# Decay differences clamped by ScalarE straight from PSUM, and the V1 projection moved ahead of the Gram products

## The chip, the cores and the metric

One Trainium2 chip, all eight cores, each running the same program on its own window of tokens. The metric is the device time of the slowest core, in microseconds. A core has TensorE (PE, matmuls, results into PSUM), VectorE (DVE), ScalarE (ACT), GpSimd (POOL) and the SyncE queue (SP), which here issues every DMA in program order.

## The reference, cut to what matters

A two-layer diffusion backbone. Layer 0 has a chunked gated DeltaNet beside a short convolution; the change lies in the preparation of the DeltaNet, per chunk of 64 tokens and head:

```python
gc = cumsum(g)                                    # log decays
decay = exp(where(tri, gc[:, None] - gc[None, :], -inf))
m = where(strict, (beta * k) @ k.T * decay, 0)    # a unit lower triangular system (I + m)
attn = where(tri, q @ k.T * decay, 0)
u, w = solve(I + m, beta * v), solve(I + m, beta * k * exp(gc))
```

q, k and v are `silu(dwconv3(h @ w_in))`, k and q then normalised. Beside it `mod = silu(cond) @ w_ada + b_ada` gives the shifts, scales and gates of both layers from a 1024 x 12288 matrix.

## The kernel before, in words

Layer 0's preparation handles four tiles of 128 tokens and four heads; "b" counts five batches (the own tile in two directions, three other tiles in one). Every engine runs one instruction list written out by hand, strictly in order, and waits on semaphores. PSUM has 8 banks; `plan_banks` hands six of them out in turn, and bank reuse is a wait (`emptied`).

The work around the change, in order:

- PE makes the running sums (`sums`), spreads them over rows with five groups of matmuls into banks `("R", b)` (L675), transposes k (`("kT", i)`) and multiplies it with itself (`("gram", i)`, L686).
- DVE (`differences`, L1467 to L1472) takes R minus the column `gc5`, cuts it at zero upwards (`xsys`) and, for b < 2, downwards (`attn`); ACT (`decay`) takes the exponentials; POOL multiplies by beta; ACT evicts kT; `system` on DVE multiplies decays and Gram products into `mdiag` and `mcross`.
- Then the triangular systems are inverted by levels. In a level PE runs three groups, `z`, `dx`, `t`, of five batches each. ACT copies z and t out, DVE subtracts dx into `ysys`, POOL masks the next `gsys`. In the gaps PE runs the projections listed in `FILL` (V1, V2, V3, q, cg, hx, bg, gate); the pair (level, gap) says after which group.
- Each projection of v goes PE (`values`, L627), ACT's middle tap (L974), DVE's convolution (`kv_conv`, L1384 to L1397), ACT's silu. `early` and `late` in DVE's list say before or after which level's `ysys` a convolution stands.

The matrix `w_ada` comes as 96 blocks of 0.5 MiB. `ada(n)` on DVE multiplies the next n blocks with `cond` (L1346); the counts per place are `ADA_GRAM`, `ADA_LEVEL`, `ADA_LAST` and others. The blocks have eight slots: SP issues block n only when block n - 8 has been consumed (L490). In the same queue, at the block counts of `ADA_AT_WEIGHTS` (28, 48, 57, 66, 71, 78, 85), stand pairs of 1 MiB projection weights (L497), each waiting for the projection whose slot it takes: after block 47 comes cg, which waits for V3 to be done. Blocks are numbered from 0. After the last level come `uw` and `A` products (L767), the scan over states and the output projection, then two ConvFFN layers.

Of the kernel before, what the change touches and what calls it, by code (L numbers as in the profile page):

```python
# [65 lines left out]
for _l in range(2):  # L66
# [5 lines left out]
    if _l == 0:  # L72
# [4 lines left out]
SPLIT_AT = {u: i for i, u in enumerate(SPLIT_UNITS)}  # L77


FILL = {(0, 2): (("V1", 0), ("V1", 1)),  # L80
# [4 lines left out]
        (5, 0): (("bg", 1),), (5, 1): (("gate", 0),), (5, 2): (("gate", 1),)}  # L85
JOIN_ORDER = (2, 3, 4, 0, 1)
ROW_NAMES = ("gate1_0", "gate2_0", "scale_1", "shift_1", "gate1_1", "gate2_1", "final")
# [91 lines left out]

USES = plan_banks()  # L180

ADA_KEYS, ADA_CONV, ADA_GATES, ADA_DECAY, ADA_GRAM, ADA_LEVEL = 6, 1, 1, 1, 4, (4, 9, 9, 9, 9, 9)
ADA_LAST, ADA_CHAIN, ADA_OWN = 8, 1, 3
ADA_AT_WEIGHTS = (28, 48, 57, 66, 71, 78, 85)

ADA_ORDER = [i for half in range(2) for s in (0, KD) for i in range(s + 4 * half, s + 4 * half + 4)] + list(range(2 * KD, ADA_BLOCKS))
# [22 lines left out]
def build(nc, t):  # L209
    ctx = ExitStack()  # L210
    with ctx:
# [3 lines left out]
        def sem(name):  # L215
            return ctx.enter_context(nc.semaphore(name))
# [150 lines left out]
        def gate_buf(*shape):  # L367
            nonlocal g_at
            n = int(np.prod(shape))
            v = gates[:, g_at:g_at + n]  # L370
            g_at += n
            if len(shape) == 2:
                return v.rearrange("p (a b) -> p a b", a=shape[0])
            if len(shape) == 3:
                return v.rearrange("p (a b c) -> p a b c", a=shape[0], b=shape[1])
            return v
# [11 lines left out]
        eto = gate_buf(2, NH)  # L388
        ekgh = gate_buf(OTHERS, 2, NH)
        ssk = gate_buf(TILES, NH)  # L390
        gc5 = sums[:, 0:20].rearrange("p (b h) -> p b h", b=NBATCH)
        tot5 = sums[:, 20:40].rearrange("p (b h) -> p b h", b=NBATCH)
        gl6 = sums[:, 40:64].rearrange("p (t a h) -> p t a h", t=OTHERS, a=2)
# [21 lines left out]
        s_ga, s_gd = sem("gate_steps_scalar"), sem("gate_steps_vector")  # L415
        s_gsum = sem("gate_exps")
        s_rk, s_qsq = sem("k_rsqrt"), sem("q_squares")
        s_dif, s_dec = sem("decay_differences"), sem("decays")
        s_cut = sem("decay_differences_below_zero")
        s_w = sem("decays_times_beta")  # L420
        s_m, s_at, s_atm = sem("systems_ready"), sem("attn_products"), sem("attn_ready")
        s_yd = sem("inverse_diagonals_placed")
# [133 lines left out]
        def _(pe):  # L556
# [102 lines left out]
            pe.wait_ge(s_silu, NH)  # L659
            for i in range(TILES):  # L660
                transposed(("kt", i), [kvf[:, h, P * i:P * (i + 1)] for h in range(NH)])

            out = begin("sums")
            pe.wait_ge(s_gd, 2)
# [14 lines left out]
            for i in range(TILES):  # L679
                pe.wait_ge(*emptied(("kt", i)))  # L680
                transposed(("kT", i), [ktok[:, i, h] for h in range(NH)])
            for i in range(TILES):
                pe.wait_ge(*emptied(("kT", i)))
                out = begin(("gram", i))
                for h in range(NH):
                    last = nc.tensor.matmul(out[:, P * h:P * (h + 1)], kT[:, i, h], kT[:, i, h], start=True, stop=True)  # L686
                end(("gram", i), last)
# [244 lines left out]
        def _(act):  # L932
# [82 lines left out]
            nc.scalar.activation(ekg, ekg, ACT.Exp).then_inc(s_gsum, 1)  # L1015

            def decay(b):
                act.wait_ge(s_dif, b + 1)
                nc.scalar.activation(xsys[:, b], xsys[:, b], ACT.Exp, scale=-1.0).then_inc(s_dec, 1)
                if b < 2:  # L1020
                    nc.scalar.activation(attn[:, b], attn[:, b], ACT.Exp).then_inc(s_dec, 1)
            for b in range(NBATCH):
                decay(b)
            for i in range(TILES):
                act.wait_ge(*filled(("kT", i)))
                nc.scalar.activation(kT[:, i], heads(bank_of(("kT", i))), ACT.Copy).then_inc(read_sem(("kT", i)), 1)
            nc.scalar.preload_act_table_set(SILU)
            kv_silu(NH)

# [18 lines left out]
                    nc.scalar.activation(sgate, heads(bank_of("gate")), ACT.Silu).then_inc(read_sem("gate"), 1)  # L1048

            side("V1")  # L1050
            for l in range(1, LEVELS):
                for b in JOIN_ORDER if l == LEVELS - 1 else range(NBATCH):
                    act.wait_ge(*filled(("z", l, b)))
                    nc.scalar.activation(zsys[:, b], half_heads(bank_of(("z", l, b))), ACT.Copy)\
                        .then_inc(read_sem(("z", l, b)), 1)
                if l == 1:
                    side("V2")
                    kv_silu(NH + 1)
                elif l == 2:
                    side("V3")  # L1060
                    kv_silu(NH + 2)
                elif l == 3:
                    side("vt")
                elif l == 4:
                    side("qss")
                elif l == 5:
                    side("bg")
                for b in range(NBATCH) if l < LEVELS - 1 else ():
                    act.wait_ge(*filled(("t", l, b)))
                    nc.scalar.activation(tsys[:, b], half_heads(bank_of(("t", l, b))), ACT.Copy)\  # L1070
                        .then_inc(read_sem(("t", l, b)), 1)
                if l == 2:
                    kv_silu(2 * NH - 1)
                elif l == 3:
                    act.wait_ge(s_conv, 2 * NH + 1)
                    nc.scalar.activation(qf[:], qf[:], ACT.Silu).then_inc(s_silu, 1)
                    act.wait_ge(s_silu, 2 * NH + 1)
                    nc.scalar.activation(extra[:, 0:512], qf[:].rearrange("p h e -> p (h e)"), ACT.Square).then_inc(s_qsq, 1)
                    nc.scalar.preload_act_table_set(LN_EXP)
                    side("cg")  # L1080
                for b in range(NBATCH) if l == IN_HALF - 1 else ():
                    act.wait_ge(*emptied(("dx", l, b)))
                    for s in range(2):
                        r = slice(HALF * s, HALF * (s + 1))
                        last = nc.scalar.activation(xsys[r, b, :, r], ysys[r, b], ACT.Copy)
                    last.then_inc(s_yd, 1)
                if l == IN_HALF - 1:
                    side("gate")
# [136 lines left out]
        def _(pool):  # L1225
# [13 lines left out]
            pool.wait_ge(s_xcol, TILES)  # L1239

            for b in range(NBATCH):
                pool.wait_ge(s_dec, 2 * b + 1 if b < 2 else b + 3)
                nc.gpsimd.tensor_tensor(xsys[:, b], xsys[:, b], along(beta5[:, b]), ALU.mult).then_inc(s_w, 1)

            for l in range(IN_HALF):
# [75 lines left out]
        def _(dve):  # L1321
# [131 lines left out]
            V.tensor_copy(sums, ready("sums")[:, 0:64]).then_inc(read_sem("sums"), 1)  # L1453
            dve.wait_ge(*emptied("sums"))
            dve.sem_inc(s_gd, 1)
            V.tensor_tensor(ekg, tot5, gc5, ALU.subtract).then_inc(s_gd, 1)
            dve.wait_ge(s_gsum, 4)
            own.tick(V.tensor_tensor(nbe, beta5, egc, ALU.mult))
# [3 lines left out]

            V.tensor_scalar(nbe[:, 0:2], nbe[:, 0:2], -1.0, None, ALU.mult).then_inc(s_gd, 1)

            def differences(b):
                r = heads(ready(("R", b)))
                V.tensor_tensor(xsys[:, b], r, along(gc5[:, b]), ALU.subtract).then_inc(read_sem(("R", b)), 1)  # L1467
                dve.wait_ge(*emptied(("R", b)))
                if b < 2:
                    V.tensor_scalar(attn[:, b], xsys[:, b], 0.0, None, ALU.min).then_inc(s_cut, 1)  # L1470
                    dve.wait_ge(s_cut, b + 1)
                V.tensor_scalar(xsys[:, b], xsys[:, b], 0.0, None, ALU.max).then_inc(s_dif, 1)  # L1472

            for b in range(NBATCH):
                differences(b)
            kv_conv(NH)
            ada(ADA_GRAM)

            sides = (slice(0, HALF), slice(HALF, P))
# [17 lines left out]
            def side(n):  # L1497
# [13 lines left out]
                elif n == "q":  # L1511
                    p = heads(ready("q"))
                    for h in range(NH):
                        own.tick(V.tensor_scalar(qf[:, h], p[:, h], tap_qkv[:, 1, h:h + 1], None, ALU.mult))
                    own.sync()
                    own_conv(qf, p, tap_qkv, 0, read_sem("q"))
                    dve.wait_ge(*emptied("q"))
                    dve.sem_inc(s_conv, 1)
                elif n == "kq":
                    p = heads(ready("kq"))  # L1520
                    for d in range(2):
                        dve.wait_ge(s_dec, 2 * d + 2)
                        V.tensor_tensor(attn[:, d], p, attn[:, d], ALU.mult).then_inc(s_at, 1)
                    dve.wait_ge(s_at, 2)
                    dve.sem_inc(read_sem("kq"), 1)
                elif n == "bg":
                    dve.wait_ge(*emptied("bg"))
                    own.sync()
                    V.tensor_tensor(yT[:, NH:], yT[:, NH:], bgf[:], ALU.mult).then_inc(s_yb, 1)
                elif n == "gate":  # L1530
                    dve.wait_ge(*emptied("gate"))
                    own.tick(V.tensor_tensor(sgate, sgate, every(col("o_norm")), ALU.mult))

            early = {1: ("V1",), 3: ("q",), 4: ("kq",)}
            late = {1: ("V2",), 2: ("V3",), 4: ("hx",), 5: ("bg",)}
            for l in range(LEVELS):
                for n in early.get(l, ()):
                    side(n)
# [327 lines left out]
```

## Time and profile before

| | us |
|---|---|
| median of 3 runs | 564.59 (564.58 to 582.47) |
| profiled execution, its own time | 564.78 |
| span of its slowest core, core 2 | 562.9 |
| spans of the other cores | 555.4 to 562.8 |
| busy: PE, DVE, ACT, POOL | 479.9, 371.1, 234.7, 83.7 |

The span runs from the first to the last instruction of the slowest core; 1.9 us of the execution's time lie outside it. Busy shares are averages over stages with different limits, so each stage is read for itself.

### The profile page before, as it was taken

To read this page: it belongs to the slowest core of one execution; us is meant where nothing else is said; L and a number is where in the kernel's file an instruction comes from. 1 tells how busy PE (TensorE), PEld (TensorE's weight loads), DVE (VectorE), ACT (ScalarE), POOL (GpSimd) and SP (SyncE) were. 2 spreads that over 40 slices of the span, in tenths; PEclk is the share of its full clock that TensorE was granted. 3 is DMA by queue.
4 is the path that set the end of the run, shared out by engine and by line. 5 is a ranking of instruction groups with operands and counts; after the bars stand their busy time and mean duration, and the time that the engine had idled before them with its cause. 6 is when DMAs were issued, how large, how long until landed. Compare 5 with 4: busy or idle time off the path is not lost.

```text
span 562.9 us, 8325 instructions; the slowest of 8 cores (555.4 to 562.9 us)
## 1 busy us (share of the span) xinstructions
PE 479.9 (85%) x3188; PEld 336.3 (60%) x3188; DVE 371.1 (66%) x627; ACT 234.7 (42%) x402; POOL 83.7 (15%) x70
## 2 busy tenths in 40 slices
PE   7267998589996989729995899999995599999994
PEld 2233338546696987627962676676654386676761
DVE  3564578994878779878776758575427557656624
ACT  4422146401432411606136655645434646746422
POOL 0000000442412287044401000102100000100000
PEclk9978997759999899869998799999997799999998
DMA  7999996403499999999339999998885259999800
GB/s 202 338 309 303 342 339 239 148 25 128 151 281 314 340 345 308 332 351 334 133 123 318 324 333 346 326 337 303 302 284 195 76 184 318 342 340 313 295 1 37
DMA packets 28125, 145.75 MB, mean 259 GB/s; under 512 B 3123, under 2 KB 3123, under 8 KB 17204
## 3 DMA queue, kind: packets, MB, share of 16 engines
q1 hardware_dynamic: 28086, 145.22, 76.9%
q8 instruction: 26, 0.43, 0.3%
q14 instruction: 13, 0.11, 0.1%
HBM read 144.16 MB, written 1.05 MB: 258 GB/s over the span
## 4 chain that ended last, share of the span: by engine, by line
PE 57%; DMA 17%; DVE 16%; ACT 4%; issue 3%; POOL 1%; SPq 1%; DVEq 0%; POOLq 0%; ACTq 0%
PE ps L894 13%; DMA ada_ring<-in_w_rows 12%; DVE junk L1346 9%; PE ps L868 8%; PE ps L870 7%; PE ps L869 7%; PE ps L627 4%; DMA ada_more<-in_w_rows 3%; PE ps L611 3%; PE ps L579 2%; PE ps L785 2%; DMA ring<-in_w_ffn 1%; PE ps L619 1%; PE ps L767 1%; PE ps L728 1%
## 5 line engine op out<-in xcount | busy, mean ns | idle before, releaser
L1640 DVE TENSOR_TENSOR w_lo<-ring,w_hi 128x2048 fp32r<-128x2048 f32 x44 | 98.9, 2288 | 24.8 <-ACT w_hi L1143 24.8
L1346 DVE SCALAR_TENSOR_TENSOR junk<-ada_ring,cond 128x1024 bf16<-128x1024 f32 x56 | 72.8, 1300 | 33.0 <-DMA ada_ring<-in_w_rows 30.3
L1143 ACT ACTIVATE w_hi<-ring 128x2048 fp32r<-128x2048 f32 x44 | 81.5, 1900 | 4.5 <-DMA ring<-in_w_ffn 2.8
L868 PE MATMUL ps<-w_hi,h_hi 128*128 128x512 f32 x176 | 76.9, 437 | 6.0 <-DVE h_lo L1658 6.0
L894 PE MATMUL ps<-ring,hid 128*128 128x512 f32 x176 | 78.8, 592 | 0.0
L870 PE MATMUL ps<-w_hi,h_lo 128*128 128x512 f32 x176 | 70.4, 400 | 0.0
L869 PE MATMUL ps<-w_lo,h_hi 128*128 128x512 f32 x176 | 70.4, 400 | 0.0
L1346 DVE SCALAR_TENSOR_TENSOR junk<-ada_more,cond 128x1024 bf16<-128x1024 f32 x40 | 57.4, 1434 | 10.1 <-DMA ada_more<-in_w_rows 6.9
L894 PEld LDWEIGHTS ps<-ring,hid 128*128 128x128 f32 x176 | 32.3, 190 | 35.4 <-issue 35.3
L1669 DVE SCALAR_TENSOR_TENSOR convd<-ps,cols,convd 128x127 f32<-128x127 f32 x44 | 13.3, 345 | 52.9 <-ACT convd L1195 52.9
L868 PEld LDWEIGHTS ps<-w_hi,h_hi 128*128 128x128 f32 x176 | 34.3, 195 | 17.9 <-issue 10.0
L869 PEld LDWEIGHTS ps<-w_lo,h_hi 128*128 128x128 f32 x176 | 34.3, 195 | 10.0 <-issue 3.3
L1187 ACT ACTIVATE gusb<-ps 128x512 f32<-128x512 f32 x22 | 13.1, 596 | 64.7 <-PE ps L870 64.7
L611 PE MATMUL ps<-hT,mix_ring 128*128 128x512 f32 x64 | 31.2, 647 | 10.1 <-DMA mix_ring<-in_w_mix 7.2
L870 PEld LDWEIGHTS ps<-w_hi,h_lo 128*128 128x128 f32 x176 | 34.2, 194 | 7.6
L1255 POOL TENSOR_TENSOR gsys<-mdiag,lmask 128x256 f32<-128x256 f32 x30 | 26.2, 895 | 45.7 <-PE ps L728 32.1
L627 PE MATMUL ps<-hT,mix_ring 128*128 128x512 f32 x64 | 31.7, 647 | 0.0
L637 PE MATMUL ps<-hT,mix_ring 128*128 128x128 f32 x256 | 31.3, 281 | 0.0
L637 PEld LDWEIGHTS ps<-hT,mix_ring 128*128 128x128 f32 x256 | 29.8, 195 | 0.5
L611 PEld LDWEIGHTS ps<-hT,mix_ring 128*128 128x128 f32 x64 | 13.1, 210 | 26.9 <-issue 26.9
L1070 ACT ACTIVATE tsys<-ps 128x256 f32<-128x256 f32 x25 | 9.4, 384 | 41.7 <-PE ps L728 40.8
L974 ACT ACTIVATE kvf<-ps,cols 128x512 f32<-128x512 f32 x8 | 5.5, 683 | 46.3 <-PE ps L627 36.9
(239 smaller groups left out, 699.5 us busy)
## 6 DMA issues: line engine op xcount, KB each, us to landing
ring<-in_w_ffn SPq DMA_DIRECT2D x67, 1024.0 KB, 8.8
ada_ring<-in_w_rows SPq DMA_DIRECT2D x56, 512.0 KB, 11.8
ada_more<-in_w_rows SPq DMA_DIRECT2D x40, 512.0 KB, 13.7
mix_ring<-in_w_mix SPq DMA_DIRECT2D x18, 1024.0 KB, 13.6
x_in<-in_x SPq DMA_DIRECT2D x3, 512.0 KB, 9.4
const<-in_const SPq DMA_DIRECT2D x1, 704.0 KB, 15.0
x<-in_x SPq DMA_DIRECT2D x1, 512.0 KB, 4.7
state<-in_state SPq DMA_DIRECT2D x1, 512.0 KB, 11.4
```

The source lines that it names most:

```text
L611: last = nc.tensor.matmul(outs[h], w[:, k % 4, P * h:P * (h + 1)], hT[:, k], start=k == 0, stop=k == KD - 1)
L627: last = nc.tensor.matmul(out, w[:, k % 4, P * h:P * (h + 1)], hT[:, k], start=k == 0, stop=k == KD - 1)
L637: last = nc.tensor.matmul(out[:, P * h:P * (h + 1)], w[k // 4][:, k % 4, P * h:P * (h + 1)], hT[:, k, 0:P], start=k == 0, stop=k == KD - 1)
L868: nc.tensor.matmul(out, hi, w_high, start=first, stop=False)
L869: nc.tensor.matmul(out, hi, w_low, start=False, stop=False)
L870: return nc.tensor.matmul(out, lo, w_high, start=False, stop=stop)
L894: last = nc.tensor.matmul(out, hid[:, j % 3, f], w[:, f, 512 * i:512 * (i + 1)], start=j == 0 and f == 0, stop=j == GROUPS - 1 and f == 1)
L1143: nc.scalar.activation(w_hi[:, HI_ORDER[v % HI_SLOTS]], ring[:, i % FFN_SLOTS], ACT.Copy).then_inc(s_whi, 1)
L1255: nc.gpsimd.tensor_tensor(gsys[:, b], mdiag[:, b], every(lmask[:, IN_HALF * b + l], n=NH, m=HALF), ALU.mult)\
L1346: V.scalar_tensor_tensor(out=junk[:], in0=block, scalar=1.0, in1=cond[:], op0=ALU.mult, op1=ALU.mult, accum_out=mod[:, b:b + 1]).then_inc( ...
L1640: V.tensor_tensor(w_lo[:, i % FFN_SLOTS], ring[:, i % FFN_SLOTS], w_hi[:, HI_ORDER[v % HI_SLOTS]].bitcast(F32), ALU.subtract).then_inc(s_w ...
L1669: own.tick(V.scalar_tensor_tensor(out=c[:, f, 1:], in0=p[:, f, 0:P - 1], scalar=tap_ffn[:, layer, 0, 2 * j + f:2 * j + f + 1], in1=c[:, f, ...
```

## The change

`differences` goes from DVE. ACT's `decay` now reads each R bank per head: Relu with the bias column `ngc5` (the negated sums, one new small DVE instruction) into `xsys`, and for b < 2 Relu of the negated input with bias `gc5` into `attn`; the `attn` exponentials stand behind all five batches. DVE copies kT in ACT's place, behind the first v convolution. V1's two halves leave level 0's gap for places ahead of `sums` and ahead of the Gram products; the rest of `FILL` moves up. On ACT the second v silu stands ahead of level 1's copies. On DVE V3's convolution stands in level 1, q's in level 2. One ada block moves from the Gram place to the last place.

```diff
-FILL = {(0, 2): (("V1", 0), ("V1", 1)),
-        (1, 0): (("V2", 0),), (1, 1): (("V2", 1),), (1, 2): (("V3", 0),),
-        (2, 0): (("V3", 1),), (2, 1): (("q", 0),), (2, 2): (("q", 1),),
-        (3, 0): (("vt", 0),), (3, 1): (("cg", 0),), (3, 2): (("cg", 1),),
-        (4, 0): (("kq", 0), ("qss", 0), ("hx", 0)), (4, 1): (("hx", 1),), (4, 2): (("bg", 0),),
+FILL = {(0, 2): (("V2", 0),),
+        (1, 0): (("V2", 1),), (1, 1): (("V3", 0),), (1, 2): (("V3", 1),),
+        (2, 0): (("q", 0),), (2, 1): (("q", 1),), (2, 2): (("vt", 0),),
+        (3, 0): (("cg", 0),), (3, 1): (("cg", 1),), (3, 2): (("kq", 0), ("qss", 0)),
+        (4, 0): (("hx", 0),), (4, 1): (("hx", 1),), (4, 2): (("bg", 0),),
...
-... ADA_GRAM ... = ... 4 ...        ADA_LAST ... = 8 ...
+... ADA_GRAM ... = ... 3 ...        ADA_LAST ... = 9 ...
@@ PE @@
             for i in range(TILES):
                 transposed(("kt", i), ...)
+            values(1, 0)
...
             for i in range(TILES):
                 pe.wait_ge(*emptied(("kt", i)))
                 transposed(("kT", i), [ktok[:, i, h] for h in range(NH)])
+            values(1, 1)
@@ ACT @@
             def decay(b):
-                act.wait_ge(s_dif, b + 1)
+                n = ("R", b)
+                act.wait_ge(*filled(n))
+                for h in range(NH):
+                    p = heads(bank_of(n))[:, h]
+                    last = nc.scalar.activation(xsys[:, b, h], p, ACT.Relu, bias=ngc5[:, b, h:h + 1])
+                    if b < 2:
+                        last = nc.scalar.activation(attn[:, b, h], p, ACT.Relu, bias=gc5[:, b, h:h + 1], scale=-1.0)
+                last.then_inc(read_sem(n), 1)
+                act.wait_ge(*emptied(n))
                 nc.scalar.activation(xsys[:, b], xsys[:, b], ACT.Exp, scale=-1.0).then_inc(s_dec, 1)
-                if b < 2:
-                    nc.scalar.activation(attn[:, b], attn[:, b], ACT.Exp).then_inc(s_dec, 1)
...
-            for i in range(TILES):
-                act.wait_ge(*filled(("kT", i)))
-                nc.scalar.activation(kT[:, i], heads(bank_of(("kT", i))), ACT.Copy).then_inc(read_sem(("kT", i)), 1)
+            for b in range(2):
+                nc.scalar.activation(attn[:, b], attn[:, b], ACT.Exp, scale=-1.0).then_inc(s_adec, 1)
             nc.scalar.preload_act_table_set(SILU)
             kv_silu(NH)
...
             side("V1")
+            kv_silu(NH + 1)
             for l in range(1, LEVELS):
+                if l == 3:
+                    side("vt")
...
                 if l == 1:
                     side("V2")
-                    kv_silu(NH + 1)
@@ DVE @@
+            V.tensor_scalar(ngc5, gc5, -1.0, None, ALU.mult).then_inc(s_ngc, 1)
...
-            for b in range(NBATCH):
-                differences(b)
             kv_conv(NH)
+            for i in range(TILES):
+                n = ("kT", i)
+                V.tensor_copy(kT[:, i], heads(ready(n))).then_inc(read_sem(n), 1)
             ada(ADA_GRAM)
...
-            early = {1: ("V1",), 3: ("q",), 4: ("kq",)}
-            late = {1: ("V2",), 2: ("V3",), 4: ("hx",), 5: ("bg",)}
+            early = {1: ("V1",), 4: ("kq",)}
+            late = {1: ("V2", "V3"), 2: ("q",), 4: ("hx",), 5: ("bg",)}
```

ACT's tap of V3 (`side("V3")`) stays where it was, behind level 2's z copies.

## Rows read from the trace of the kernel before

**Rows 1.** The chain of waits, 84 to 310 us: start, length (us), engine, tile, line.

```profile
119.57 9.70 PE ps L627 x16
...
144.57 1.24 DVE junk L1346 x2
...
156.76 13.34 DMA ada_ring<-in_w_rows
...
225.13 17.64 DMA ada_more<-in_w_rows
...
251.67 6.85 PE ps L767 x24
```

**Rows 2.** Windows of the trace, all engines: stretch, busy times, granted clock, DMA share, GB/s.

```profile
102.00:104.00 2.00, 1.41 (x6) 1.41 (x7) 1.89 (x5) 2.00 (x5) 1.28 (x2) 0.50 0.00 0
...
124.00:126.00 2.00, 2.00 (x5) 0.87 (x4) 1.85 (x3) 0.00 (x0) 0.45 (x1) 0.79 0.41 66
...
134.00:144.00 10.00, 10.00 (x173) 6.67 (x171) 3.76 (x11) 2.41 (x6) 0.00 (x0) 1.00 0.01 2
...
154.00:155.00 1.00, 1.00 (x42) 1.00 (x39) 0.92 (x2) 0.95 (x2) 1.00 (x1) 1.00 0.25 98
...
157.00:158.00 1.00, 1.00 (x11) 1.00 (x10) 1.00 (x3) 0.00 (x0) 0.00 (x0) 1.00 1.07 377
...
230.00:250.00 20.00, 10.11 (x206) 7.57 (x202) 13.55 (x23) 8.44 (x20) 5.99 (x4) 0.84 1.01 344
```

**Rows 3.** Timeline of the DMA queue's issues (SP), 60 to 300 us: start, length.

```profile
145.82 4.62 SPq L490 DMA_DIRECT2D ada_more<-in_w_rows  x4
...
153.74 0.80 SPq L497 DMA_DIRECT2D mix_ring<-in_w_mix  x2
```

**Rows 4.** Timeline of VectorE, 76 to 300 us: start, length, line, operands, wait before it.

```profile
94.12 0.69 DVE L1467 TENSOR_TENSOR xsys<-ps,gates 128x512 f32<-128x512 f32 x1
...
101.31 0.15 DVE L1384 TENSOR_TENSOR diag<-ps,cols 128x7 f32<-128x7 f32 x1
...
103.55 1.22 DVE L1346 SCALAR_TENSOR_TENSOR junk<-ada_more,cond 128x1024 bf16<-128x1024 f32 x1
...
108.71 0.41 DVE L1487 TENSOR_TENSOR mdiag<-ps,xsys 64x256 f32<-64x256 f32 x1
...
117.16 0.48 DVE L1488 SCALAR_TENSOR_TENSOR mcross<-ps,cols,xsys 64x256 f32<-64x256 f32 x1
...
122.71 1.21 DVE L1346 SCALAR_TENSOR_TENSOR junk<-ada_ring,cond 128x1024 bf16<-128x1024 f32 x1
...
142.32 0.17 DVE L1384 TENSOR_TENSOR diag<-ps,cols 128x7 f32<-128x7 f32 x1 [3.99 <-ACT kvf L974]
...
246.20 1.87 DVE L1346 SCALAR_TENSOR_TENSOR junk<-ada_ring,cond 128x1024 bf16<-128x1024 f32 x1
...
248.00 4.41 DVE L1547 TENSOR_SCALAR xsys<-ps 64x256 f32<-64x256 f32 x10
```

**Rows 5.** Timeline of TensorE, 60 to 150 us.

```profile
86.91 1.91 PE L666 MATMUL ps<-gates,const 128*128 128x4 f32 x10 [1.78 <-DVE gates L1443]
...
102.59 6.30 PE L686 MATMUL ps<-kT 128*128 128x128 f32 x32 [3.25 <-ACT kT L1026]
...
129.20 2.55 PE L728 MATMUL ps<-ysys,gsys 64*64 64x64 f32 x80
...
131.68 3.70 PE L627 MATMUL ps<-hT,mix_ring 128*128 128x512 f32 x8
```

**Rows 6.** Timeline of ScalarE, 76 to 300 us.

```profile
93.43 0.20 ACT L1015 ACTIVATE gates<-gates 128x20 f32<-128x20 f32 x1
...
95.77 0.63 ACT L1019 ACTIVATE xsys<-xsys 128x512 f32<-128x512 f32 x1 [2.13 <-DVE xsys L1472]
...
104.02 1.28 ACT L1027 ACT_TABLE_LOAD   x1
...
280.23 2.18 ACT L1116 ACTIVATE oi<-ps,gates 128x128 f32<-128x128 f32 x8 [11.72 <-PE ps L716]
```

More of the change, by code:

```diff
@@ L180 @@
 USES = plan_banks()
-ADA_KEYS, ADA_CONV, ADA_GATES, ADA_DECAY, ADA_GRAM, ADA_LEVEL = 6, 1, 1, 1, 4, (4, 9, 9, 9, 9, 9)
-ADA_LAST, ADA_CHAIN, ADA_OWN = 8, 1, 3
+ADA_KEYS, ADA_CONV, ADA_GATES, ADA_DECAY, ADA_GRAM, ADA_LEVEL = 6, 1, 1, 1, 3, (4, 9, 9, 9, 9, 9)
+ADA_LAST, ADA_CHAIN, ADA_OWN = 9, 1, 3
 ADA_AT_WEIGHTS = (28, 48, 57, 66, 71, 78, 85)
@@ L390, in build @@
         ssk = gate_buf(TILES, NH)
+        ngc5 = gate_buf(NBATCH, NH)
+        assert g_at <= 512
         gc5 = sums[:, 0:20].rearrange("p (b h) -> p b h", b=NBATCH)
@@ L417, in build @@
         s_rk, s_qsq = sem("k_rsqrt"), sem("q_squares")
-        s_dif, s_dec = sem("decay_differences"), sem("decays")
-        s_cut = sem("decay_differences_below_zero")
+        s_ngc, s_dec = sem("negated_sums"), sem("decays")
+        s_adec = sem("decays_of_attention")
         s_w = sem("decays_times_beta")
@@ L1017, in decay @@
             def decay(b):
-                act.wait_ge(s_dif, b + 1)
+                n = ("R", b)
[7 more added lines that the diff above has]
+                act.wait_ge(*emptied(n))
                 nc.scalar.activation(xsys[:, b], xsys[:, b], ACT.Exp, scale=-1.0).then_inc(s_dec, 1)
-                if b < 2:
-                    nc.scalar.activation(attn[:, b], attn[:, b], ACT.Exp).then_inc(s_dec, 1)
+            act.wait_ge(s_ngc, 1)
             for b in range(NBATCH):
                 decay(b)
-            for i in range(TILES):
-                act.wait_ge(*filled(("kT", i)))
-                nc.scalar.activation(kT[:, i], heads(bank_of(("kT", i))), ACT.Copy).then_inc(read_sem(("kT", i)), 1)
+            for b in range(2):
+                nc.scalar.activation(attn[:, b], attn[:, b], ACT.Exp, scale=-1.0).then_inc(s_adec, 1)
             nc.scalar.preload_act_table_set(SILU)
@@ L1061, in _ @@
                     kv_silu(NH + 2)
+                    kv_silu(2 * NH - 1)
                 elif l == 3:
-                    side("vt")
+                    act.wait_ge(s_conv, 2 * NH + 1)
+                    nc.scalar.activation(qf[:], qf[:], ACT.Silu).then_inc(s_silu, 1)
+                    act.wait_ge(s_silu, 2 * NH + 1)
+                    nc.scalar.activation(extra[:, 0:512], qf[:].rearrange("p h e -> p (h e)"), ACT.Square).then_inc(s_qsq, 1)
+                    nc.scalar.preload_act_table_set(LN_EXP)
                 elif l == 4:
@@ L1071, in _ @@
                         .then_inc(read_sem(("t", l, b)), 1)
[L1072 to L1079, printed above, removed]
+                if l == 3:
                     side("cg")
@@ L1241, in _ @@
             for b in range(NBATCH):
-                pool.wait_ge(s_dec, 2 * b + 1 if b < 2 else b + 3)
+                pool.wait_ge(s_dec, b + 1)
                 nc.gpsimd.tensor_tensor(xsys[:, b], xsys[:, b], along(beta5[:, b]), ALU.mult).then_inc(s_w, 1)
@@ L1463, in _ @@
             V.tensor_scalar(nbe[:, 0:2], nbe[:, 0:2], -1.0, None, ALU.mult).then_inc(s_gd, 1)
[L1465 to L1472, printed above, removed]
-            for b in range(NBATCH):
-                differences(b)
             kv_conv(NH)
+            for i in range(TILES):
+                n = ("kT", i)
+                V.tensor_copy(kT[:, i], heads(ready(n))).then_inc(read_sem(n), 1)
             ada(ADA_GRAM)
@@ L1521, in side @@
                     for d in range(2):
-                        dve.wait_ge(s_dec, 2 * d + 2)
+                        dve.wait_ge(s_adec, d + 1)
                         V.tensor_tensor(attn[:, d], p, attn[:, d], ALU.mult).then_inc(s_at, 1)
```

## Prediction

> **What bounds the kernel now.** I read the chain of waits first, from the edited place to the FFN [rows 1]. It runs over VectorE's differences, TensorE's V1 matmuls, VectorE's ada blocks, and from 157 us on again and again over DMAs that bring ada blocks; then VectorE's last level lets TensorE start the uw products at 251.67, and nothing after that waits for an older debt. So whatever the start of level 6 on VectorE gains or loses, the end gains or loses.
>
> The windows [rows 2] say what this DMA part is. The DMA engines are empty while SP's queue waits for VectorE to consume ada blocks (share 0.01 in 134 to 144 us), have a hole at 154 to 155 (0.25), are full at 157 to 158 (1.07) and stay full: 1.01 at 344 GB/s in 230 to 250, while TensorE is half idle. From about 156 us on the transfers are the bound, and one in the chain lasts 17.64 us from issue to landing [rows 1], as it stands behind a long queue. The question is therefore not how many microseconds of VectorE work go, but (a) when the transfers become continuous and (b) how many bytes must land before level 6.
>
> Before that point it is an in-order relay. SP issues four blocks (44 to 47) from 145.82 and the cg pair at 153.74 [rows 3]; the first of these issues follows the first ada block of level 1 at 144.57 [rows 1]. That block stands behind V2's convolution, which starts at 142.32 after 3.99 us of idling for ScalarE's tap [rows 4]. Call the start of level 1's ada blocks S: S = 144.57 now.
>
> **Part by part.**
>
> *Differences.* VectorE loses 94.12 to 101.31, 7.2 us [rows 4]. It gets four kT copies of 512 columns from PSUM, at about the 0.69 us of the first difference: 2.8 us. The negation is one tiny instruction more, 0.1 us.
>
> *Relus.* ScalarE is free at 93.6 [rows 6]. It gets 8 Relus for each of the first two batches and 4 for each of the others, 28. No Relu with a bias column from PSUM is in this trace. The nearest row is eight 128x128 reads of PSUM with a scale column, 2.18 us, 0.27 each [rows 6]: 7.6 us in all. As a dear end I take 0.38, about one such instruction without overlap; a gain is excluded, since the instructions are added. An Exp and the hand-over ahead of it cost 0.6 (Exp row 0.63). What hangs on this is not the Exps (the last xsys one ends near 104.3, before the Gram products are read) but PSUM: the six banks turn, so kT3's transpose takes R2's bank. R2 is free at 93.6 + 2.2 + 0.6 + 2.2 + 0.6 + 1.1 = 100.3, and kT3 stands at 100.8. VectorE's kT copies behind `kv_conv(NH)` have time to spare: that convolution ends at 94.2 + 2.25 = 96.5.
>
> By the Trainium skill, page "ScalarE: Activation LUTs", section "Rules for kernel authors", relu belongs on VectorE; by the same page's figure (an estimate: 0.39 us less 0.09 overlap for 128 columns) the 28 would take 8.2 us and kT3 0.5 us more. It speaks against the change; the banks above are how it would bite.
>
> *V1, first half.* TensorE idles 1.78 us at 85.1, before `sums` at 86.91 [rows 5]. Eight matmuls take 3.70 us [rows 5], so sums starts at 88.8, 1.9 us later. I take nothing for it: VectorE comes for sums only behind ktok and one ada block, shortly ahead of ScalarE's 93.43 [rows 6]. Without that cover it is up to 1.9 us.
>
> *V1, second half.* It starts at 100.8, after about 3.5 us of gaps caused by the R banks, and all four Gram products stand behind it. Price: 3.7 us at 2.4 GHz. After such gaps the granted clock was 0.50 at 102 to 104, and in V1's sixteen matmuls, begun at half clock, it came back only in 124 to 126 [rows 2]; these took 9.70 [rows 1] where twice 3.70 is 7.4, so a cold start costs up to 2.4 us more. Hence 3.7 to 6.1. The first Gram product (a quarter of 6.30 cold [rows 5], half that warm) is there at 105.4 to 107.8. VectorE, after the kT copies (101.5) and three blocks of 1.3 us (103.55 to 108.71 is four of them [rows 4]), is ready at 105.5. The first system starts at 105.5 to 107.8 instead of 108.71 [rows 4]: of 7 us removed 0.9 to 3.2 are left.
>
> *Levels 0 and 1.* The systems take 108.71 to 117.64, 8.9 us, as before, and TensorE goes on 1.9 later (119.57 [rows 1]), now at 116.3 to 118.6. Then: V2 first half 3.7 plus the cold 2.4; z 2.5 [rows 5]; V2 second half 3.7; dx 2.5; V3 first half 3.7; t 2.5; V3 second half 3.7; level 2's z 2.5: 27.2 us, to 143.5 to 145.8. ScalarE's level 1 copies now wait for VectorE's V1 convolution and its silu; systems' end (117.64) + 5.1 to the blocks at 122.71 [rows 4], four blocks 5.4, the convolution 2.3 and the silu 0.6 put them level with V2's end, so that costs nothing here, and some tenths if VectorE is late.
>
> *V3's convolution in `late[1]`.* This is the added wait. VectorE stands at it from about 136 on, as ScalarE taps V3 only behind level 2's z copies; behind it are queued all nine ada blocks of level 1, and behind those SP's whole queue. Tap 1.1 us after z's end (last copy and tap), convolution 2.25 (142.32 to 144.57 [rows 1, 4]): S = 146.9 to 149.2, that is 2.3 to 4.6 later, although V3 leaves TensorE 10 us earlier. The Relu's dear end adds 20 x 0.11 = 2.2; a warm V2 takes off 2.4.
>
> *Transfers.* With one block less in `ADA_GRAM`, five blocks (43 to 47) instead of four precede cg. The first is issued at S + 1.3 and moves about 1 us later (estimate from share and issues around 146); five of 0.52 MB at 344 GB/s [rows 2] are 7.6 us: cg moves from S + 9.9 = 156.8 to 159.1, against 156 now. Cost 0.8 to 3.1 us. V3's early end, which now delays cg until 153.74 [rows 3], is hidden: cg's place in the queue needs block 39 consumed, at S + 6.7. From then on VectorE's other lags (q's convolution ahead of level 2's blocks) stay under the queue of 4 to 8 MB in flight; that cover would fail where SP falls more than some 7 us behind.
>
> *One block less before level 6.* VectorE enters level 6 after block 79 instead of 80: the block at 246.20 to 248.00 goes, 1.8 us plus the gap, gain 1.9 [rows 4]. It comes back in `ADA_LAST`, where the scan's first add waits for TensorE; about 1 us of spare is left there.
>
> **Sum**, at the cold end, since both the gap rows and V1's row show half clock: +3.1 - 1.9 = +1.2; at the warm end +0.8 - 1.9 = -1.1. I take +0.8, nearer the cold end. Against the profiled execution: 564.78 + 0.8, 565.5 us; its own time is 0.2 above the median.
>
> **The rivals.**
>
> *Faster: TensorE stays at 2.4 GHz.* The first half of V1 closes the gap before sums, and the granted clock would have to survive the R-bank gaps and the t groups. Then V2 costs 3.7 and S = 144.5, the transfers turn continuous 1.6 us earlier and level 6 comes 3.5 earlier: 561.3. For: the 1.78 and 3.25 us of waiting [rows 5] get V1 to fill them. Against: the half clock after gaps of the same size [rows 2].
>
> *Slower: VectorE held by V3.* One mechanism, at `late[1]`: if the Relus run at 0.38 and TensorE is cold, S = 151.4, cg starts at 161.3, and +5.3 - 1.9 gives +3.4: 568.2. It decides from S = 148.0 on, where the later transfers eat the saved block. For: nothing else is queued at VectorE between 136 and 147. Against: the 0.27 row.
>
> *Slower: tables.* If Relu were not in the loaded set, each batch would need two loads of 1.28 us [rows 6], ten in all; five before R2 is free, 6.4 us later for kT3, and 571 to 573. Against: Square and Copy run in this trace between Ln and Exp without a load. The Trainium skill, "ScalarE: Activation LUTs", section "Table sets: the hidden batching unit", says that relu is in every set, so by it this does not happen.
>
> *It does not do what it says.* If the transfers are bound by something that neither S nor the saved block moves, the time stays 564.7.
>
> **Chances.** Forecast (564 to 567) 0.48; warm TensorE (561 to 564) 0.27; held by V3 (567 to 569.5) 0.15; tables 0.03; no effect 0.07. The range reaches over the first three: 561.3 to 569.0. About 2%, 11 us, is what a measurement of this kernel can tell from no change; only tables with a further loss, or a gain of all the idle transfer time (20 us and more between 100 and 156), would pass it: faster 0.02, same 0.95, slower 0.03.
>
> **What would show it.** Relus at 0.27 each; kT3's transpose waiting for R2; half clock in V1's second half; the first system at 105 to 108; VectorE idle about 10 us before V3's convolution, for ScalarE's tap, and S at 147 to 149; cg issued right behind block 47; DMA share near 1 from S + 2 on; level 6's VectorE behind two blocks after the last DMA wait. I am wrong if S lies before 144, if the share drops below 0.9 between 165 and 240, or if level 6 starts at another wait than a DMA's.

## Result and the profile after

The changed kernel is slower: 589.02 us median of 4 runs (583.12 to 615.79) against 572.06 (564.58 to 582.47) of the kernel before, ratio 1.0334, 95% interval 1.0289 to 1.0378. The prediction was 565.5 us and no change: wrong. The profiled execution took 583.74 us, its slowest core 582.0.

In many executions of every kernel, the one before too, and in all four of the changed kernel, some pairs of neighbouring cores show a mean granted clock under 0.905 and end some 10 us later, so the kernels are compared below by the mean span of the other, undisturbed cores. These means are 568.2 us (20 cores) after and 559.2 to 560.1 before. The steps of the change are therefore worth 8 to 9 us, about half of the 17 in the medians; that the change brings the other half is not shown. I read the changed kernel on core 4 (span 566.4, clock 0.920).

The chain of waits of the changed kernel, core 4, which answers to [rows 1]:

```profile
137.53 3.63 PE ps L629 x8
...
146.99 1.24 DVE junk L1357 x2
...
155.95 14.86 DMA ada_ring<-in_w_rows
...
175.52 17.02 DMA ada_ring<-in_w_rows
...
198.57 1.21 DVE attn L1527 x2
199.97 1.12 PE ps L732 x16
201.09 6.10 PE ps L639 x32
207.20 2.48 PE ps L732 x80
...
217.50 1.15 DVE junk L1357 x2
...
232.79 15.42 DMA ada_more<-in_w_rows
...
255.29 8.03 PE ps L771 x24
```

Up to 198 us it is the chain that was forecast: V3 on TensorE, V3's convolution, level 1's ada blocks at 146.99, then transfers. But between 198.57 and 217.50 the chain is on engines again: VectorE's product of kq and decays, then TensorE's z of level 4, hx, dx, hx, and only then the next ada block. The uw products start at 255.29, and at 250.22 on the same core before.

Windows of the same core, answering to [rows 2]:

```profile
102.00:104.00 2.00, 2.00 (x14) 1.52 (x14) 1.90 (x3) 1.95 (x5) 1.64 (x2) 1.00 0.68 252
...
134.00:144.00 10.00, 10.00 (x174) 6.89 (x173) 0.13 (x1) 3.77 (x11) 2.14 (x4) 1.00 0.02 3
...
190.00:205.00 15.00, 5.03 (x34) 4.94 (x35) 8.24 (x12) 0.74 (x3) 9.26 (x8) 0.50 1.00 345
...
215.00:220.00 5.00, 4.94 (x76) 4.81 (x74) 4.80 (x13) 1.15 (x3) 0.00 (x0) 1.00 0.08 29
230.00:250.00 20.00, 13.27 (x253) 9.24 (x251) 15.23 (x25) 9.21 (x22) 7.68 (x6) 1.00 0.99 319
```

VectorE idles through 134 to 144 (0.13 busy) where it had worked 3.76. The new fact is 215 to 220: the DMA engines, full before and after, are empty (0.08, 29 GB/s). In 195 to 235 the eight cores' DMA engines lost 5.6 to 7.2 us (one less the share, times 40); before, 0.0 to 0.4.

The DMA queue's issues (SP), answering to [rows 3]:

```profile
149.59 4.34 SPq L492 DMA_DIRECT2D ada_more<-in_w_rows  x4
153.98 1.21 SPq L499 DMA_DIRECT2D mix_ring<-in_w_mix  x2
...
197.26 21.74 SPq L492 DMA_DIRECT2D ada_more<-in_w_rows  x3
219.04 0.91 SPq L499 DMA_DIRECT2D mix_ring<-in_w_mix  x2
```

The third of the three blocks issued from 197.26 on waits for a slot until VectorE has done its first block of level 4; the gate pair behind it leaves at 219.04, and at 205.45 on the same core before. That is the hole.

VectorE, answering to [rows 4]:

```profile
99.46 0.69 DVE L1480 COPY kT<-ps 128x512 f32<-128x512 f32 x1 [1.00 <-PE ps L581]
...
105.40 0.41 DVE L1491 TENSOR_TENSOR mdiag<-ps,xsys 64x256 f32<-64x256 f32 x1
...
144.75 0.17 DVE L1395 TENSOR_TENSOR diag<-ps,cols 128x7 f32<-128x7 f32 x1 [10.62 <-ACT kvf L978]
...
198.49 1.28 DVE L1527 TENSOR_TENSOR attn<-ps,attn 128x512 f32<-128x512 f32 x2
207.86 2.29 DVE L1558 TENSOR_TENSOR ysys<-ysys,ps 128x256 f32<-128x256 f32 x5 [8.09 <-PE ps L732]
...
251.62 4.41 DVE L1551 TENSOR_SCALAR xsys<-ps 64x256 f32<-64x256 f32 x10
```

TensorE, answering to [rows 5], with the place that the prediction did not look at:

```profile
99.25 3.60 PE L629 MATMUL ps<-hT,mix_ring 128*128 128x512 f32 x8
102.69 3.73 PE L690 MATMUL ps<-kT 128*128 128x128 f32 x32
...
116.18 5.89 PE L629 MATMUL ps<-hT,mix_ring 128*128 128x512 f32 x8
...
181.61 1.16 PE L720 MATMUL ps<-qf,kT 128*128 128x128 f32 x8
...
199.97 1.12 PE L732 MATMUL ps<-ysys,gsys 64*64 64x64 f32 x16 [11.74 <-DVEq L1529]
201.02 6.17 PE L639 MATMUL ps<-hT,mix_ring 128*128 128x128 f32 x32
```

Here is the first cause. kq, the product of k and q (L720), moved with qss, the sums of q's squares, from behind level 4's z to a place in front of it. It now fills the bank that `plan_banks` hands next to z's fifth batch. VectorE reads that bank and gives it back only at `early[4]` (the release that the trace names DVEq, L1529), and that stands behind all nine ada blocks of level 3, at 198.49. So z's last 16 matmuls wait 11.74 us (11.74 to 13.20 on all eight cores), TensorE restarts at the 0.50 clock (hx 6.17 us, where warm halves take 3.84), VectorE waits 8.09 for z and dx, and with it the ada blocks, the slots and SP. Before, kq came behind z, and its bank went next to dx's fifth batch; on the same core:

```profile
190.89 1.16 PE L716 MATMUL ps<-qf,kT 128*128 128x128 f32 x8
...
200.87 0.78 PE L728 MATMUL ps<-zsys,tsys 64*64 64x64 f32 x16 [2.34 <-DVEq L1525]
```

A wait for the same release was there already, with 2.34 us; the move made it five times as long.

ScalarE, answering to [rows 6]:

```profile
92.58 0.37 ACT L1027 ACTIVATE xsys<-ps,gates 128x128 f32<-128x128 f32 x1
92.83 0.37 ACT L1029 ACTIVATE attn<-ps,gates 128x128 f32<-128x128 f32 x1
...
97.52 1.12 ACT L1027 ACTIVATE xsys<-ps,gates 128x128 f32<-128x128 f32 x4
...
103.75 1.28 ACT L1038 ACT_TABLE_LOAD   x1
```

Starts lie 0.25 us apart, and no table load stands among Relus and Exps.

### The profile page after: what moved, and what is told of

The parts are those of the page before. It is cut to its first block, busy times and chain, and to the rows that moved or that the text cites. A ratio compares the mean times of both kernels' runs of the same rounds, so it can differ in the third digit from the quotient of the medians.

```text
span 582.0 us, 8343 instructions; the slowest of 8 cores (566.4 to 582.0 us)
## 1 busy us (share of the span) xinstructions
PE 492.9 (85%) x3188; PEld 346.7 (60%) x3188; DVE 363.2 (62%) x620; ACT 239.6 (41%) x426; POOL 81.2 (14%) x70
## 4 chain that ended last, share of the span: by engine, by line
PE 59%; DMA 16%; DVE 15%; ACT 5%; issue 4%; DVEq 0%; SPq 0%; ACTq 0%
PE ps L898 13%; DMA ada_ring<-in_w_rows 10%; DVE junk L1357 9%; PE ps L872 7%; PE ps L874 7%; PE ps L873 7%; DMA ada_more<-in_w_rows 3%; PE ps L629 3%; PE ps L613 3%; PE ps L581 2%; PE ps L732 2%; PE ps L789 2%; DMA ring<-in_w_ffn 2%; PE ps L639 2%; PE ps L771 1%
## 5 line engine op out<-in xcount | busy, mean ns | idle before, releaser
L1357 DVE SCALAR_TENSOR_TENSOR junk<-ada_ring,cond 128x1024 bf16<-128x1024 f32 x56 | 70.9, 1266 | 36.7 <-DMA ada_ring<-in_w_rows 33.2
L613 PE MATMUL ps<-hT,mix_ring 128*128 128x512 f32 x64 | 32.2, 664 | 10.9 <-ACTq L972 10.9
L639 PE MATMUL ps<-hT,mix_ring 128*128 128x128 f32 x256 | 38.2, 321 | 0.0
L639 PEld LDWEIGHTS ps<-hT,mix_ring 128*128 128x128 f32 x256 | 36.5, 232 | 0.7
L1266 POOL TENSOR_TENSOR gsys<-mdiag,lmask 128x256 f32<-128x256 f32 x30 | 28.2, 960 | 53.9 <-PE ps L732 44.8
L629 PE MATMUL ps<-hT,mix_ring 128*128 128x512 f32 x64 | 32.8, 663 | 0.0
L613 PEld LDWEIGHTS ps<-hT,mix_ring 128*128 128x128 f32 x64 | 13.4, 214 | 28.5 <-issue 28.5
L732 PE MATMUL ps<-ysys,gsys 64*64 64x64 f32 x400 | 14.7, 238 | 13.2 <-DVEq L1529 13.2
```

The lines of the kernel that those rows point to most:

```text
L613: last = nc.tensor.matmul(outs[h], w[:, k % 4, P * h:P * (h + 1)], hT[:, k], start=k == 0, stop=k == KD - 1)
L629: last = nc.tensor.matmul(out, w[:, k % 4, P * h:P * (h + 1)], hT[:, k], start=k == 0, stop=k == KD - 1)
L639: last = nc.tensor.matmul(out[:, P * h:P * (h + 1)], w[k // 4][:, k % 4, P * h:P * (h + 1)], hT[:, k, 0:P], start=k == 0, stop=k == KD - 1)
L732: last = nc.tensor.matmul(out[to, HALF * h:HALF * (h + 1)], lhs[by, h], rhs[by, h] if rhs is not half_ident else half_ident[by], start=Tru ...
L1266: nc.gpsimd.tensor_tensor(gsys[:, b], mdiag[:, b], every(lmask[:, IN_HALF * b + l], n=NH, m=HALF), ALU.mult)\
L1357: V.scalar_tensor_tensor(out=junk[:], in0=block, scalar=1.0, in1=cond[:], op0=ALU.mult, op1=ALU.mult, accum_out=mod[:, b:b + 1]).then_inc( ...
```

## Experiments

Theory: kq's bank costs the time. Rival: V3's convolution ahead of level 1's ada blocks costs it. The table gives all runs; "cores" are the undisturbed ones, with a standard deviation of 2.3 to 4.0 us, so that a mean of 20 or more is good to about 0.9. Some differences below are taken between chips; the kernel before differs by 0.9 between them. Ratios are given where comparable runs gave one.

| kernel | median us (runs) | before on that chip | ratio [95%] | mean of cores us (cores) |
|---|---|---|---|---|
| before, three chips | | 569.36, 571.12, 580.06 | | 559.3, 560.1, 559.2 (122, 88, 38) |
| changed, first time | 589.02 (4) | 572.06 | 1.0334 [1.0289, 1.0378] | 568.2 (20) |
| changed again | 580.29 (4) | 571.12 | | 568.0 (26) |
| kq back | 573.36 (4) | 569.36 | 1.0103 [0.9953, 1.0254] | 561.7 (22) |
| VectorE takes kq first | 570.27 (10) | 569.36 | 1.0056 [1.0008, 1.0105] | 561.7 (66) |
| V3 back | 572.17 (6) | 569.36 | | 557.3 (34) |
| both back | 565.52 (6) | 571.12 | 0.9719 [0.9592, 0.9845] | 550.3 (38) |
| both back, again | 568.57 (8) | 580.06 | | 550.2 (30) |
| kq first, V3 back | 566.93 (5) | 571.12 | | 550.8 (26) |
| before, kq early alone | 568.67 (10) | 569.36 | 1.0027 [0.9977, 1.0077] | 561.7 (68) |
| before, Relus alone | 572.34 (10) | 571.12 | 0.9967 [0.9902, 1.0033] | 560.0 (62) |
| changed, no Relus | 595.07 (7) | 580.06 | | 567.1 (26) |
| both back, no Relus | 566.37 (6) | 580.06 | | 550.4 (30) |
| both back, Gram 4 / last 8 | 572.68 (6) | 580.06 | | 552.2 (18) |

**kq back behind z of level 4**, the rest as changed:

```diff
-        (3, 0): ..., (3, 2): (("kq", 0), ("qss", 0)),
-        (4, 0): (("hx", 0),), ...
+        (3, 0): ...,
+        (4, 0): (("kq", 0), ("qss", 0), ("hx", 0)), ...
```

> The changed kernel, with the products kq and qss put back behind level 4's z group (gap (4, 0), ahead of hx) on TensorE; nothing else. Theory A (PSUM bank: in the changed kernel kq takes the bank that the last z batch of level 4 needs, and VectorE reads kq only behind level 3's ada blocks; TensorE waits 11.7 to 13.2 us there, starts cold, hx and the gate transfers come late, and the DMA engines run empty near 215 to 225 us): the wait shrinks to 2 us or less, the DMA share stays at 0.9 or more from 160 to 240 us, the gate pair is issued near 208 to 212 us instead of 219, and the time falls to 564 to 570 us. Rival B (VectorE held by V3's convolution in level 1): this kernel keeps that wait, so the time stays at 578 us or more. Rival C (the lower granted clock of 0.81 on several cores from 130 us on comes with the change's busier TensorE): the clock means stay at 0.88 to 0.90 on several cores and the time stays at 575 us or more although the wait is gone.

TensorE of this kernel, core 4, at the same place:

```profile
195.55 2.08 PE L731 MATMUL ps<-zsys,tsys 64*64 64x64 f32 x64
198.80 0.68 PE L731 MATMUL ps<-zsys,tsys 64*64 64x64 f32 x16 [1.17 <-DVEq L1528]
```

The long wait is gone. What waits for the bank is dx, for 1.2 us on this core and 1.2 to 4.6 over all eight, where 2 or less was expected. The hole in 195 to 235 has shrunk to 0 to 1.6 us, and 6.4 of the 8 to 9 us are back. 2.4 stay against the kernel before on this chip. The median, 573.36, lies above the expected 564 to 570, and the ratio's interval (0.9953 to 1.0254) doesn't part this kernel from the one before.

**VectorE takes kq first**, TensorE's order as changed:

```diff
-            early = {1: ("V1",), 4: ("kq",)}
-            late = {1: ("V2", "V3"), 2: ("q",), ...}
+            early = {1: ("V1",)}
+            late = {1: ("V2", "V3"), 2: ("q",), 3: ("kq",), ...}
```

> The changed kernel, with VectorE's two products on kq put behind level 3's dx group, ahead of level 3's ada blocks, so that kq's bank is free some 15 us earlier; TensorE's order stays as changed. Theory A (PSUM bank): TensorE's wait at level 4's z is gone though kq still stands ahead of it, the hole in the DMA share near 215 to 225 us closes, 563 to 569 us. Rival B: no effect on V3's wait, 578 us or more. A rival to the bank inside theory A (it is the place of kq on TensorE, not who frees its bank, that costs): the wait would stay at 10 us and the time with it.

VectorE of this kernel, core 4:

```profile
181.74 1.29 DVE L1527 TENSOR_TENSOR attn<-ps,attn 128x512 f32<-128x512 f32 x2 [3.26 <-PE ps L720]
183.24 1.50 DVE L1357 SCALAR_TENSOR_TENSOR junk<-ada_more,cond 128x1024 bf16<-128x1024 f32 x1 [0.21 <-DVE attn L1527]
```

VectorE now frees the bank ahead of level 3's blocks, at the price of 3.26 us of idling for kq, and the result is the same 561.7. On all eight cores the wait for the bank is gone, and in 195 to 235 the DMA engines lose at most 0.4 us. So it is not kq's place on TensorE that costs, but when the bank's reader comes. The median just misses the expected 563 to 569.

**V3 back**: V3's convolution behind level 2, the kq step as changed.

```diff
-            late = {1: ("V2", "V3"), 2: ("q",), ...}
+            late = {1: ("V2",), 2: ("V3", "q"), ...}
```

> The changed kernel, with V3's convolution put back behind level 2's dx group on VectorE, ahead of q's; nothing else. Theory A (PSUM bank of kq): the wait of 11 us or more at level 4's z stays and the time stays near that of the changed kernel, within 5 us. Rival B (V3's convolution holds VectorE for 10 us in level 1 and moves the start of the ada blocks of level 1 to 147 us and later): that start moves back to about 135 us, the transfers become continuous ten us earlier, and the time falls by 8 us or more, to 575 or less. Rival C (the clock comes with the change): several cores stay at 0.88 to 0.90.

Core 4's window with the hole:

```profile
200.00:210.00 10.00, 10.00 (x204) 9.62 (x203) 8.63 (x21) 3.83 (x10) 0.00 (x0) 1.00 0.34 118
```

The wait for kq's bank stays (9.0 to 11.3 us) and the hole with it, yet the cores end 10.8 us earlier than those of the changed kernel and 2.0 earlier than before. So neither theory is the whole: V3's place is dearer than the bank.

**Both back**, the two edits together:

> The changed kernel with kq's product back behind z of level 4 and V3's convolution back behind level 2. Theory (both together: V3's convolution ahead of level 1's ada blocks makes the transfers start late, and kq's PSUM bank, which VectorE gives back only behind level 3's blocks, then empties them): level 1's ada blocks start near 133 us as with V3 alone put back, TensorE's wait ahead of level 4's z is under 4 us, the DMA share stays at 0.9 and above from 165 to 250, and the undisturbed cores end at 551 to 555 us, a ratio of 0.975 to 0.99. Rival (V3's place is the whole loss, the bank wait falls into time that nobody needs): the time of V3 alone put back, 563 to 565 us, within 1 us.

VectorE's row of level 1's first ada block, core 4:

```profile
132.46 1.22 DVE L1356 SCALAR_TENSOR_TENSOR junk<-ada_ring,cond 128x1024 bf16<-128x1024 f32 x1
```

The cg pair in the same core's DMA queue:

```profile
139.60 0.80 SPq L498 DMA_DIRECT2D mix_ring<-in_w_mix  x2
```

The block runs at 132.46, 12.2 us ahead of the same core before (144.68); 4.0 of these 12.2 lie ahead of every edited place, as this core is earlier by that much when TensorE first transposes k (`("kt", i)`, ahead of `sums`; 79.34 against 83.32). Counted from there the block comes 8.7 us earlier in the mean of the eight cores. The cg pair leaves 14.4 us earlier than in the changed kernel (153.98), 2.4 of them by the same token. From 140 us on the DMA share of core 4 stays at 0.93 or more, and level 6 begins at 232.8 to 239.9 over the cores instead of 240.5 to 248.0. The undisturbed cores end 9.8 us earlier than before on this chip (550.3 against 560.1), 1.7%, a little more than the expected 551 to 555. The ratio is 0.9719 with an interval of 0.9592 to 0.9845: this version is faster than both kernels, but whether by more than 2% is open. The two costs add: kq's bank is 6.4 us with V3 in front (568.1 to 561.7) and 7.0 without (557.3 to 550.3), V3's place 10.8 and 11.4.

**Both back, again**, on a third chip:

> The version with both steps put back again, beside its two variants on one chip. Theory: undisturbed cores at 549.5 to 551.5 us, ratio 0.97 to 0.985. Rival (the first time's 0.972 was its few runs): ratio over 0.985.

550.2 us on undisturbed cores against 559.2 before, 9.0 us. The runs that can be compared, two of each kernel (568.35 and 569.20 against 577.80 and 578.87), stand at 0.983, in the expected 0.97 to 0.985 but too few for an interval.

**kq first, V3 back**: the edits of the second and the third experiment together.

> The changed kernel with V3's convolution behind level 2, and VectorE reading kq's bank right behind its level 3 work, ahead of level 3's last ada blocks, TensorE's order as changed. Theory (what matters is when VectorE gives the bank back, not where TensorE writes it): as the kernel with both put back, within 2 us, no wait over 4 us ahead of level 4's z. Rival (kq's product among level 3's gaps costs TensorE or VectorE itself): 2 to 4 us more than the kernel with both put back.

550.8, within 2 us of both back, and no core waits for the bank: again the reader's place counts.

**The changed kernel again**, on the chip of both back:

> The changed kernel again, on the chip of the others, so that they can be compared without a chip between them. Theory: undisturbed cores end near 568 us, 9 us behind those of the kernel before; TensorE waits 11 to 13 us for kq's bank on every core; ratio 1.015 to 1.035. Rival (the first job's chip made it look slow): ratio under 1.01.

568.0 on undisturbed cores against 560.1 before, and waits of 11.3 to 12.9 us on all eight cores of its trace. Its one run with eight undisturbed cores took 575.93, those of the kernel before 564.93 to 568.10: 8 to 11 us. So the first result was no matter of its chip. One comparable run gives no ratio.

**kq early alone**, in the kernel before:

```diff
-        (3, 0): ..., (3, 2): (("cg", 1),),
-        (4, 0): (("kq", 0), ("qss", 0), ("hx", 0)), ...
+        (3, 0): ..., (3, 2): (("cg", 1), ("kq", 0), ("qss", 0)),
+        (4, 0): (("hx", 0),), ...
```

> The kernel before, with kq and qss alone moved up into gap (3, 2), ahead of level 4's z group; all the rest as before. Theory A: it alone brings the wait of 8 us or more at a z batch of level 4 and a hole in the DMA share between 200 and 230 us, and costs 4 to 10 us: 569 to 575 us. Rivals B and C, which blame other parts: within 2 us of the kernel before.

TensorE, core 4:

```profile
195.44 1.12 PE L728 MATMUL ps<-ysys,gsys 64*64 64x64 f32 x16 [9.58 <-DVEq L1525]
```

The wait is nearly as long, 7.6 to 10.4 us, but costs 2.4 where 4 to 10 were expected, and the ratio (1.0027, 0.9977 to 1.0077) is one of no change. Over three kernels the price goes with the DMA engines' lost time in 195 to 235, not with the wait: 1.6 to 4.0 us here (mean 3.1, price 2.4), 3.6 to 7.2 in the changed kernel run again (mean 5.7, price 6.4), 6.8 to 9.2 with V3 back (mean 7.8, price 7.0). Why the same wait opens a smaller hole here was not tried.

**Relus alone**, in the kernel before: the Relus on ScalarE and kT's copies on VectorE, all else as before.

> The kernel before with the differences as Relus of ScalarE and kT's copies on VectorE, and nothing else: V1 and all later steps where they were. Theory (this part is worth little): Relus at 0.25 to 0.27 us, VectorE reaches the first system 1 to 2 us earlier than at 108.71, ratio 0.995 to 1.003, undisturbed cores at 557 to 560. Rival (the Relus hold the R banks, and with them kT3 and the Gram products, longer than VectorE did): the first system at 109 us or later, ratio 1.005 to 1.015.

560.0, before 560.1. Counted from TensorE's first transposes of k, the first system comes 0.8 us earlier in the mean of the eight cores (25.5 against 26.3), where 1 to 2 were expected, and nothing of that reaches the end.

**The changed kernel without the Relus** (the differences on VectorE and kT's copies on ScalarE as before):

> The changed kernel without its Relu part: VectorE subtracts and clamps as in the kernel before, ScalarE copies kT; V1's move and all later steps as changed. Theory (the loss comes with the later steps that V1's move draws along, the Relus have no share in it): kq's bank wait of 11 us or more and VectorE's hold at V3 are both there, ratio 1.01 to 1.035, undisturbed cores at 567 to 571 us. Rival (the Relus cause the loss): undisturbed cores at 560 to 563, ratio under 1.008.

567.1, 1 us from the changed kernel, which is within the noise: no share of the Relus in the loss can be seen.

**Both back, without the Relus**: V1's move with its steps and the ada block.

> The kernel with both steps put back, without the Relu part: V1's move alone. Theory (the gain of 9 us of the version with both put back is V1's move; the Relu part lets VectorE reach the systems earlier and gives 2 to 4 us of it): first system 2 to 5 us later, level 1's ada blocks later by the same, undisturbed cores at 552 to 554. Rival (the Relus give nothing, since V2's tap sets the start of level 1's blocks): 550 to 551, as with them.

550.4. The theory fell: the Relus give nothing here either. The gain over the kernel before, 9 us, comes from V1's move with the steps that it draws along and the ada block; the next experiment parts off the block.

**Both back, with the old block counts**:

```diff
-ADA_GRAM ... = ... 3 ...        ADA_LAST ... = 9 ...
+ADA_GRAM ... = ... 4 ...        ADA_LAST ... = 8 ...
```

> The version with both steps put back, with four ada blocks beside the Gram products again and eight behind level 6 (the change takes three and nine). Theory (blocks before level 6 wait for their transfers, so one more costs its 1.9 us, as the prediction's sum had it): undisturbed cores 1 to 3 us later than those of the version with three, which are at 550.3. Rival (the count before level 6 no longer matters once the transfers start at 133 us): within 0.7 us.

552.2 against 550.2, 2.0 with an uncertainty of about 1: as expected, though on 18 cores. V1's move with its steps keeps about 7 of the 9 us.

## Why the prediction was wrong

**The step that failed** is in the part on transfers: "From then on VectorE's other lags (q's convolution ahead of level 2's blocks) stay under the queue of 4 to 8 MB in flight". That sentence covers every later step of the change, and names only q's convolution. The move of kq and qss from behind level 4's z to in front of it stands nowhere in the working and so was put at nothing: not the bank that the product fills, nor who gets it next, nor that its reader stands behind nine ada blocks. The bank's release already showed as a wait before (2.34 us on core 4), so the question could have been put to that trace. The runs show a wait of 11.3 to 13.2 us, a hole in the transfers, and a price of 6.4 us. The sentence's own limit was right: that cover "would fail where SP falls more than some 7 us behind", and the gate pair was 13.6 later. The prediction's sign of being wrong, "if the share drops below 0.9 between 165 and 240", caught it: 0.08 in 215 to 220.

**S, the start of level 1's ada blocks**, came as forecast, but single cores don't show it. The prediction has 146.9 to 149.2, 2.3 to 4.6 later than core 2. Core 4 had 146.99, the eight cores of the changed kernel run again 146.0 to 151.7, those of before 139.8 to 144.7; the means, 148.9 and 142.6, are 6.3 apart. Part of that is no work of the change, as the cores of a trace come to TensorE's first transposes of k, ahead of every edited place, up to 5 us apart. Counted from there S moved from 61.7 to 66.0 us, 4.3 later (4.2 with VectorE taking kq first), and the first system from 26.3 to 24.5, 1.8 earlier, in the forecast's 0.9 to 3.2. The rival "held by V3" has its 10.62 us of idling, as forecast.

**The sum without kq.** With kq cured 2.4 us of loss are left (561.7 against 559.3, on 88 cores of two kernels), where the sum had 0.8, 1.2 at its cold end and 3.4 in the rival "held by V3". The transfers' term was therefore some 1 to 2 us small; which part of it, no run parts off.

**V1 and V3** were two large terms whose difference was seen and whose sizes were not. V1's move with its ada block gives 9 us at the end, V3's place takes 11 back: counted from the first transposes of k, S comes 8.7 us earlier with both steps back, and V3's place moves it 13 later (from 53.1 to 66.0). The prediction worked along the chain with V3 in it; it never worked out S without V3's convolution, which would have named the edit to be undone.

**Right**: the Relus' 0.25 us against 0.27; the bank turn (kT3's transpose waits 1.06 us for ScalarE on core 4, at 98.8); cg behind block 47; one block less before level 6, 2.0 (good to 1) against 1.9; no tables. **Half right**: V1's second half took 3.60 us on core 4, the warm end, but in the changed kernel run again it did so on three cores and took 4.76 to 6.00 on the other five, toward the cold end. V2's first half began cold, as the forecast had it: 5.89 on core 4, 5.00 to 6.07 over the cores run again. So the rival "warm TensorE" didn't come about.

With the Relus 7.2 us of VectorE's work [rows 4] became 28 Relus of 0.25 us on ScalarE, at no price and no gain that could be measured (560.0 against 560.1, 550.2 against 550.4). The Trainium skill, page "ScalarE: Activation LUTs", section "Rules for kernel authors", puts relu on VectorE. The runs here neither bear that rule out nor speak against it.

## What to carry to other kernels

When a step is moved in a hand-written order, list what it holds as well as what it takes: the PSUM bank that it fills, the next tile that gets this bank, and where the bank's reader stands on its own engine. Here a reader placed behind a run of transfer-bound blocks held the bank until these were done. And when a change moves two steps against each other, price each by itself: a small net may be a gain of 9 us with a loss of 11 on top, and the loss can be taken back.

## What the runs showed that was not expected

The price of a wait on TensorE was not its length: 8 to 10 us of waiting cost 2.4 in one order and 9 to 13 us cost 6.4 to 7.0 in two others; each time it was about the time for which the DMA engines ran empty behind it. That is read from three kernels and was not tested by itself.

The cores of one program are also not alike. The start of level 1's ada blocks differs by 4 to 5 us between the cores of the kernel before (139.75 on core 5, 144.68 on core 4), and the whole of it is there when TensorE first transposes k, on core 4 and then on core 5:

```profile
83.32 1.97 PE L579 MATMUL ps<-const,kvf 128*128 128x128 f32 x16
...
77.96 1.97 PE L579 MATMUL ps<-const,kvf 128*128 128x128 f32 x16
```

From there to level 1's ada blocks both take nearly the same, 61.4 and 61.8 us. So a forecast for an edited place is better made, and checked, in distances from a point ahead of the edit than in times from the span's start. Why the cores differ there was not tried.
